# A decoder trunk with eight experts: 2 MB weight transfers on two queues and pieces of twice the size in the expert stage

## The diff under test

The expert stage is written anew; the rest of the program stays as it is.

- A transfer is 2 MB (a rectangle of 512 x 1024, or 1024 x 512 for the last gate and up block), so a row of w13 in it is 4 KB long where it was 2 KB. There are 21 transfers per expert in place of 42, and four raw buffers of 2 MB (`mraw`) in place of three of 1 MB. `mraw` lies over buffers that only the mixer and the cross-attention need.
- SP issues the even transfers, ACT the odd ones, on its own queue, right behind the high copy of the first half of every second transfer.
- A piece is 128 x 2048, half of a transfer: 42 pieces per expert in place of 84. `mhi` and `mlo` again hold three pieces, now of twice the size.
- The hidden columns go in steps of 1024 (the last has 512), so the SiLU, the product and the copies of the turned block are 128 x 1024, four of each per expert in place of seven.
- The loops over pairs and over the middle blocks are gone: all eight experts are written out, and only the loop over passes stays.
- The pieces of the first expert are no longer split ahead of the router; two transfers (now 4 MB, 2 MB before) are still issued ahead of it. Two memsets ahead of the router go.

The number and shape of the matmuls, transposes and gathers, and the bytes, stay the same, but for the gather of a ninth, unused expert at the end of the last one, which goes.

```diff
+HC = 1024
+SLOT = 4 * HC
+PART = SLOT // 2
+SLOTS = 4
+RING = 3
...
+MOE_LOADS = [("gate", 0, 0), ("gate", 0, 1), ("up", 0, 0), ("up", 0, 1), ("gate", 1, 0), ("gate", 1, 1),
+             ("down", 0, 0), ("down", 0, 1), ("up", 1, 0), ("up", 1, 1), ("gate", 2, 0), ("gate", 2, 1),
+             ("down", 1, 0), ("down", 1, 1), ("up", 2, 0), ("up", 2, 1), ("gate", 3, 0), ("up", 3, 0),
+             ("down", 2, 0), ("down", 2, 1), ("down", 3, 0)]
+LOADS = len(MOE_LOADS)
+PARTS = 2 * LOADS
+STEPS = 4
+PASS_LOADS = NE * LOADS
...
+        mraw = moe_only.enter_context(nc.sbuf_tensor("sb_mraw", [P, SLOTS, SLOT], F32))
...
+        def ring(n):
+
+            return mhi[:, n % RING, :], mlo[:, n % RING, :]
+
+        def raw_part(n):
+
+            return mraw[:, n // 2 % SLOTS, n % 2 * PART:(n % 2 + 1) * PART]
+
+        def moe_load(eng, n):
+
+            e, (what, i, s) = n // LOADS % NE, MOE_LOADS[n % LOADS]
+            w = hidden_width(i)
+            if what == "down":
+                src = t["moe_w2"][0, e, HC * i + 512 * s:HC * i + 512 * (s + 1), :]
+            else:
+                col = HC * i + (EXP if what == "up" else 0)
+                k = 512 if w == HC else D
+                src = t["moe_w13"][0, e, k * s:k * (s + 1), col:col + w]
+            eng.dma_start(mraw[:, n % SLOTS, :].rearrange("p (k n) -> p k n", n=D if what == "down" else w),
+                         src.rearrange("(k p) n -> p k n", p=P)).then_inc(m_full[n % SLOTS], 16)
...
-                    def moe_load(q, e, f, what, i, base=None):
-
-                        k = MIX_BLOCKS + f
-                        for half in range(2):
-                            n = q * (PIECES * MOE_BLOCKS) + 2 * (2 * k + half - RAW) + 2
-                            if base is not None:
-                                n = n + base * (3 * PIECES)
-                            sp.wait_ge(lo_done, past("lo_done") + n)
-                            slot = full[(2 * k + half) % RAW]
-                            if what == "down":
...
+                    moe_load(sp, 0)
+                    moe_load(sp, 1)
+                    sp.wait_ge(L["npass_ready"], 1)
+                    npass = sp.value_load(npass_i[0:1, 0:1], min_val=1, max_val=TT)
+                    sp.wait_ge(L["x_score"], past("x_score") + HEADS)
+                    sp.wait_ge(L["x_o"], past("x_o") + HEADS)
+                    with sp.Fori(0, npass) as ps:
+                        for n in range(2, PASS_LOADS + 2, 2):
+                            if n == 2:
+                                sp.wait_ge(L["m_lo"], ps * PASS_PARTS + 1)
...
+                                sp.wait_ge(L["m_lo"], ps * PASS_PARTS + (2 * (n - SLOTS) + 3))
+                            moe_load(sp, n)
...
+                        def into_hidden(e, what, i, banks):
+
+                            w = hidden_width(i)
+                            first, parts = moe_part(what, i), 4 * w // HC
+                            if what == "gate" and i > 0:
+                                pe.wait_ge(L["m_silu"], (ps * NE + e) * STEPS + i)
+                            if what == "up" and i > 0:
+                                pe.wait_ge(L["m_hid"], (ps * NE + e) * STEPS + (i if i < STEPS - 1 else i - 1))
+                            for j in range(parts):
+                                pe.wait_ge(L["m_lo"], ps * PASS_PARTS + (e * PARTS + first + j + 2))
+                                part = [f.rearrange("p (k n) -> p k n", n=w) for f in ring(e * PARTS + first + j)]
+                                deep = KC // parts
+                                for k in range(deep):
+                                    for c in range(w // 512):
+                                        ins = product(bank[banks[c]][:, :], both(part, ALL, k, slice(c * 512, (c + 1) * 512)),
+                                                      both(hg[e % 2], ALL, j * deep + k, ALL),
+                                                      start=(j == 0 and k == 0), stop=(j == parts - 1 and k == deep - 1))
+                                ins.then_inc(L["m_used"], 1)
+                                after_part(e, first + j)
...
+                        for e in range(NE):
+                            pe.wait_ge(L["m_gather_lo"], (ps * NE + e) * 2 + 2)
+                            into_hidden(e, "gate", 0, (0, 1))
+                            into_hidden(e, "up", 0, (2, 3))
+                            into_hidden(e, "gate", 1, (0, 1))
+                            out_of_hidden(e, 0)
+                            into_hidden(e, "up", 1, (2, 3))
+                            into_hidden(e, "gate", 2, (0, 1))
+                            out_of_hidden(e, 1)
+                            into_hidden(e, "up", 2, (2, 3))
+                            into_hidden(e, "gate", 3, (0,))
+                            into_hidden(e, "up", 3, (1,))
+                            out_of_hidden(e, 2)
+                            out_of_hidden(e, 3)
...
+                    if l == 1 and ahead(k, p)[0] >= MIX_BLOCKS:
+                        return
...
+                        def high(e, d):
+
+
+                            n = e * PARTS + d
+                            if n >= RING:
+                                act.wait_ge(L["m_used"], ps * PASS_PARTS + (n - RING + 1))
+                            if n % 2 == 0:
+                                act.wait_ge(m_full[n // 2 % SLOTS],
+                                            (ps * (PASS_LOADS // SLOTS) + (n // 2 // SLOTS + 1)) * 16)
+                            act.activation(ring(n)[0], raw_part(n), ACT.Copy).then_inc(L["m_hi"], 1)
+                            if n % 4 == 2:
+                                moe_load(act, (n + 4) // 2)
...
+                        for e in range(NE):
+                            for d in range(PARTS):
+                                high(e, d)
+                                if e == 0 and d == RING - 1:
+                                    gathered(0, 0)
+                                    gathered(0, 1)
+                                if e > 0 and d == 1:
+                                    outputs(e - 1)
+                                if d == 6:
+                                    silu(e, 0)
+                                if d == 12:
+                                    hidden_turned(e, 0)
+                                if d == 14:
+                                    silu(e, 1)
+                                if d == 17:
+                                    gates_turned(e)
+                                if d == 24:
+                                    hidden_turned(e, 1)
+                                if d == 26:
+                                    silu(e, 2)
+                                if d == 36:
+                                    hidden_turned(e, 2)
+                                    silu(e, 3)
+                                if e + 1 < NE and d in (38, 39):
+                                    gathered(e + 1, d - 38)
+                                if d == 40:
+                                    hidden_turned(e, 3)
...
+                        def low(e, d):
+                            n = e * PARTS + d
+                            dve.wait_ge(L["m_hi"], ps * PASS_PARTS + (n + 1))
+                            hi, lo = ring(n)
+                            dve.tensor_tensor(lo, raw_part(n), hi.bitcast(F32), ALU.subtract).then_inc(L["m_lo"], 1)
...
```

More of the change, by code:

```diff
@@ L472, in load, with wait_free @@
                     .then_inc(full[(2 * k + half) % RAW], 16)
[L474 removed]
+            def wait_free(k, half):
                 n = 2 * (2 * k + half - RAW) + 2
[L477 to L478 removed]
                 sp.wait_ge(lo_done, past("lo_done") + n)
@@ L1025, in ff_turn, with ff_down @@
                     ins.then_inc(L["hid_tr"], 1)
-                def ff_down(f, tiles, w, n, first, last, q=None, half=0, after=None):
+                def ff_down(f, tiles, w, n, first, last):
                     pe.wait_ge(L["hidT_ready"], past("hidT_ready") + n + 1)
```

524 lines of the change are left out of this document (257 added, 267 removed).

## What the kernel has to compute

```python
def swiglu(h, w13, w2):
    gate, up = jnp.split(h @ w13, 2, axis=-1)
    return (jax.nn.silu(gate) * up) @ w2

def moe_swiglu(h, router, w13, w2):
    logits = (h @ router).astype(jnp.float32)
    top_val, top_idx = lax.top_k(logits, TOP_K)
    top_w = jax.nn.softmax(top_val, axis=-1)
    ...
    for e in range(N_EXPERTS):
        out = out + gate[..., e:e + 1] * swiglu(h, w13[e], w2[e])
    return out
```

## The kernel as it stood

| what | value |
|---|---|
| profiled execution | 2282.23 us |
| its span | 2280.1 us |
| PE busy (matmuls) | 2134.6 us, 94% of the span |
| DVE busy | 1556.2 us, 68% |
| ACT busy | 1395.0 us, 61% |
| DMA bytes | 519.85 MB, mean 228 GB/s |
| transfers into `sb_raw` for the experts | 338 of 1024 KB, all issued by SP |
| first expert matmul | at 1180.7 us |
| last expert matmul | at 2263.3 us |

### Profiler output for the unedited kernel

The page is one execution under the profiler, slowest core; times in us unless marked ns, Lnnn a source line. Parts: engine busy times, 40 slices in busy tenths (PEclk is TensorE's granted clock), DMA queues, the critical chain, the costliest instruction groups (busy, mean ns, idle before and its releaser), DMA issues.

```text
span 2280.1 us, 30051 instructions
## 1 busy us (share of the span) xinstructions
PE 2134.6 (94%) x10182; PEld 1678.8 (74%) x10182; DVE 1556.2 (68%) x1876; ACT 1395.0 (61%) x1707; POOL 22.5 (1%) x54
## 2 busy tenths in 40 slices
PE   6999999979998999999969999999999999999997
PEld 5865778868877866778857777777776777767775
DVE  3755565545544935664458888788888888888887
ACT  4656545544435646645447777676777777777676
POOL 2100000000000000000000000000000000000000
PEclk9999999989999999999979999999999999999999
DMA  4542445335543532445329999899998999989996
GB/s 151 169 148 93 148 148 173 124 111 194 193 152 93 184 130 75 166 159 174 111 104 339 327 321 347 281 342 317 336 342 293 344 312 343 326 300 346 311 348 243
DMA packets 247213, 519.85 MB, mean 228 GB/s; under 512 B 8600, under 2 KB 43552, under 8 KB 247120
## 3 DMA queue, kind: packets, MB, share of 16 engines
q1 hardware_dynamic: 245696, 516.19, 66.5%
q0 software_dynamic: 1136, 1.43, 0.3%
q10 hardware_dynamic: 288, 1.05, 0.1%
HBM read 517.59 MB, written 1.05 MB: 227 GB/s over the span
## 4 chain that ended last, share of the span: by engine, by line
PE 55%; DVE 15%; DMA 14%; ACT 9%; issue 7%; DVEq 0%; SPq 0%; ACTq 0%; POOLq 0%
PE bank L690 16%; PE bank L692 15%; PE bank L691 15%; DMA sb_raw<-in_moe_w_dram 14%; DVE sb_wlo L1635 8%; ACT sb_whi L1211 6%; PE bank L1087 1%; PE bank L871 1%; PE bank L867 1%; PE bank L1102 1%; DVE sb_qk L1726 1%; PE bank L852 1%; DVE sb_Hlo L1976 1%; DVE sb_Blo L1625 1%; PE bank L933 1%
## 5 line engine op out<-in xcount | busy, mean ns | idle before, releaser
L1635 DVE TENSOR_TENSOR sb_wlo<-sb_raw,sb_whi 128x1024 fp32r<-128x1024 f32 (+1 forms) x985 | 1190.3, 1218 | 582.3 <-ACT sb_whi L1211 569.2
L1211 ACT ACTIVATE sb_whi<-sb_raw 128x1024 fp32r<-128x1024 f32 (+1 forms) x985 | 1032.7, 1056 | 670.7 <-PE bank L692 486.5
L690 PE MATMUL bank<-sb_whi,sb_Bhi 128*128 128x512 f32 (+1 forms) x1216 | 508.8, 418 | 31.8 <-DVE sb_wlo L1635 18.9
L692 PE MATMUL bank<-sb_whi,sb_Blo 128*128 128x512 f32 (+1 forms) x1216 | 474.5, 390 | 0.0
L691 PE MATMUL bank<-sb_wlo,sb_Bhi 128*128 128x512 f32 (+1 forms) x1216 | 473.9, 390 | 0.0
L690 PE MATMUL bank<-sb_whi,sb_Hhi 128*128 128x512 f32 x1112 | 447.2, 402 | 21.0 <-DVE sb_Hlo L1976 7.2
L692 PE MATMUL bank<-sb_whi,sb_Hlo 128*128 128x512 f32 x1112 | 435.7, 392 | 0.0
L691 PE MATMUL bank<-sb_wlo,sb_Hhi 128*128 128x512 f32 x1112 | 435.0, 391 | 0.0
L690 PEld LDWEIGHTS bank<-sb_whi,sb_Bhi 128*128 128x128 f32 x1216 | 229.9, 189 | 132.9 <-DVE sb_wlo L1635 70.4
L690 PEld LDWEIGHTS bank<-sb_whi,sb_Hhi 128*128 128x128 f32 x1112 | 209.3, 188 | 99.3 <-issue 28.5
L692 PEld LDWEIGHTS bank<-sb_whi,sb_Blo 128*128 128x128 f32 x1216 | 229.6, 189 | 50.8
(11 more groups left out here) (301 smaller groups left out, 1494.3 us busy)
## 6 DMA issues: line engine op xcount, KB each, us to landing
sb_raw<-in_moe_w_dram SPq DMA_DIRECT2D x338, 1024.0 KB, 5.1
sb_raw<-in_w_in_dram SPq DMA_DIRECT2D x64, 1024.0 KB, 5.1
sb_raw<-in_ffn_w_dram SPq DMA_DIRECT2D x30, 1024.0 KB, 5.0
sb_raw<-in_x_wkv_dram SPq DMA_DIRECT2D x16, 1024.0 KB, 5.3
sb_raw<-in_gla_proj_dram SPq DMA_DIRECT2D x8, 1024.0 KB, 5.0
sb_raw<-in_m_proj_dram SPq DMA_DIRECT2D x8, 1024.0 KB, 5.0
sb_raw<-in_w_out_dram SPq DMA_DIRECT2D x8, 1024.0 KB, 5.0
sb_raw<-in_x_wq_dram SPq DMA_DIRECT2D x8, 1024.0 KB, 5.2
```

Source lines behind the costliest of these rows:

```text
L690: pe.matmul(ps, stationary[0], moving[0], start=start, stop=False)
L692: return pe.matmul(ps, stationary[1], moving[0], start=False, stop=stop)
L1211: act.activation(split_piece(whi, k, p, kind, w)[0:rows], raw_piece(k, p, kind, w)[0:rows], ACT.Copy)\
L1635: dve.tensor_tensor(split_piece(wlo, k, p, kind, w)[0:rows], raw_piece(k, p, kind, w)[0:rows], split_piece(whi, k, p, kind, w)[0:rows].bit ...
```

## Expected

DMA, ACT, DVE and PE wait in turn, three buffers too few. Span 2280.1 - 40.5 (stage) + 1.0 (start) - 1.3 (end) - 0.6 (splits) = 2238.7, median 2239 us; forecast 2218 to 2258, whole range 2200 to 2290.

## On the chip

The edit saved 2.9% of the run time.

The changed kernel takes **2215.39 us** (median of 4 runs, 2213.21 to 2217.16), the kernel before on the same chip 2282.57 us (4 runs, 2279.94 to 2284.76). The ratio is 0.9706, with a 95% interval of 0.9689 to 0.9723: 67 us less. It lies inside the whole range of 2200 to 2290 because that range takes in the first rival, in which PE sets the pace everywhere (2206 us).

What follows compares the result with a forecast made beforehand.

Steps and rivals of the forecast that it cites:

- the first rival: Expert stage: copies and DMA keep up, PE bounds everywhere; 126.6 us per expert, stage 1009.6, kernel 2206 us; chance 0.25.
- What bounds the kernel before: Expert stage: DMA, ACT, DVE and PE wait in turn, three buffers too few; PE loses some 80 us.
- The rate: Expert-stage transfers: 0.40 MB/us taken, between 0.345 if the dips stay and 0.410 with none.
- The dips: Half microsecond between two transfers where the DMA drops to 119 GB/s; once per 2 MB after, once per MB before.
- ACT and DVE: Expert stage: a 2048-column piece costs ACT 2.02 us, DVE 2.30; per expert 100 and 112 us, below PE's 125.
- The queue of ACT: Plain pieces: ACT issues each odd transfer after a copy, so its transfer ends last, not PE; 130.7 us per expert.
- The formula for T: Plain pieces: period of a round of two transfers, four pieces, from shared landing; 12.3 us taken, PE needs 11.04.
- Pair ends: End of each pair of experts: DVE and PE stand still, the clock falls; about 16 us, counted within the stage's gain.
- Start: From number of passes to first expert matmul: ACT must first copy three pieces; 1 us more, bounds 0 and 5.
- End: Gap ahead of the last scatters: a last copy for a useless transfer goes; 1.3 us less (0 to 1.6).
- Slower, by two queues that take turns at the old rate: Expert stage: engines alternate between queues with a dip each turn; 136.9 us per expert, kernel 2289 us; chance 0.17.

Runs made afterwards that it cites:

- the new build: Changed kernel with SP alone issuing 1 MB transfers of one piece each: 2283.87 us with three raw buffers (3 MB), 2209.77 us with six (6 MB).

## Review

### Why the prediction missed, point by point

- **What bounds the kernel before.** Right: ACT, DVE, PE and the transfers pass their delays round because the raw buffer is short. In the new build this is shown, since 3 MB take the time of the kernel before (ratio 1.0009) and 6 MB take 0.9681, with nothing else changed in the stage. To the kernel before itself it is carried over, by its lead of 4.6 us against a landing of 5.1; more depth with the old pieces was not tried.
- **The rate.** R = 0.40 was hardly put to the test, since PE takes the data at 348 GB/s with a DMA share of 0.91 (382 at full share, between the bounds of 345 and 410). The dips, on which the bounds of R rested, are worth nothing (1 MB and 2 MB alike).
- **ACT and DVE.** 2.02 and 2.30 us were forecast for a piece; 1.919 and 2.291 came. An issue by ACT took 0.37 us where 0.40 was taken. Neither engine became the bound.
- **The queue of ACT: the step that failed.** The sum has "ACT copies (2.0) and issues m+2 at 2.4". The trace has the issue at the start of that copy, 1.9 us earlier. An engine's row in program order gave the place of the DMA, but not that it waits for the end of the instruction ahead of it; only a semaphore makes it wait. The rival named this condition itself ("ACT's issue not waiting for its copy"), and with it the stage that it priced at 1009.6 us came out at 1008.8. It had a chance of 0.25.
- **The formula for T, a second miss in the same step.** With the issue truly late, T = 12.3 gives a stage of 1042 us, but the experiment has 1103. In the formula each transfer lands 1 us after the last byte of two fairly shared ones; in the trace ACT waits 200.9 us in 64 times, 3.1 each. That they stand at the odd transfers is as the formula had it; their size is not. Which part of the further 61 us is the sharing, which the lower clock (0.98), and which the extra wait in ACT's row was not separated. The two misses point opposite ways, so it is in part luck that 2239 us came within 24 us of the measured time: with the issue where the sum had it, the kernel takes 2309.4.
- **Pair ends.** Their 16 us were mis-sized: writing the loops out gave 6.4. The gaps were real, but beside another bound a gap's length is no price.
- **Start.** 1 us more was forecast between the number of passes and the first matmul; 0.1 less came (10.62 against 10.76). The stage starts 6.0 us later all the same, where 0.4 was forecast (1.0 here, less 0.6 for the splits ahead of the router). Among the kernels that share this code ahead of the stage, the first expert matmul lies between 1182.8 and 1188.1 us, and in the old code without its loops at 1178.9. Part of it goes with the granted clock: from 1000 to 1100 us it is 0.97 where the stage starts at 1186.67 and at 1188.08 (two buffers), and 1.00 where it starts at 1180.66 (before), 1182.78 (the late issue) and 1183.33 (three buffers), but also where it starts at 1185.16 (the transposes). What lowers it is open, and so is the rest; the 6.0 us are a tenth of the effect, with the opposite sign.
- **End.** 1.3 us less forecast; the way from the last expert matmul to the first scatter fell from 2.54 to 1.17 us, 1.37 less.
- **Slower, by two queues that take turns at the old rate.** It did not come, since PE's pace left room. But sharing has its price: perhaps 5 us as the kernel stands, and 99 us (2309.4 against 2210.4) once the issue is late.

The profiled execution was forecast at 2240.8 us and took 2213.2 (2.1 above its span, as before). Of these 27.6 us the stage has 33.6 (1042.4 forecast, 1008.8 measured); the later start gives back 5.6 (0.4 forecast, 6.0 measured), and the tail 0.4. So the miss is one term: the round of 12.3 us in the plain pieces, where PE's 11.04 hold.

The shortest kernels are those without the second queue: three buffers of 2 MB at 2209.59, six of 1 MB at 2209.77, four of 2 MB at 2210.18. Between them nothing can be told. The first needs 2 MB less than the changed kernel. PE is busy for 999.8 of 1000 us in its stage, so more must come from PE's own work. Depth alone, with the old pieces and nothing else changed, was not tried.

### What to carry to other kernels

Before a queue or a transfer size is changed, compute the lead of each buffer: the time from the instruction that frees it to the one that wants it again, at the pace of the engine that should be the bound. Where it is shorter than a landing (4.1 us against 5.1 here), every piece loses time whatever the size; where it is longer (9.6 against 8), more depth, larger transfers and a second queue bring nothing. Put transfers that are needed in order on one queue, so that the one needed first lands first, and if an engine that computes must issue one, look in its trace whether the issue stands at the start or at the end of the instruction ahead of it.

### What the runs showed of the hardware that was not expected

- A DMA that ACT issues behind an ACTIVATE started together with it (1450.10 both), not after it, and three of 83 started 0.88 us before it; with a semaphore wait between them it started 0.03 us after its end. 1.9 us of this kind were worth 94 us of the whole kernel.
- Of two transfers of 2 MB issued nearly together, the first landed in 9.0 us on one queue and in 11.4 on two; the second landed in 13.6 both times. Issued 5.6 to 7.3 us apart on one queue they land in 8.1 us (median).
- One gap of PE at the end of a pair, 3.81 us long, with a granted clock of 0.60 behind it, looked like 5 us of price; all of them together, with the inner branches, were worth 6.4.
- 26 transposes ahead of the gather, with idle time between them, left its granted clock at 0.70 and its length at 5.3 us.
